# A hybrid decoder layer on eight cores: weights stored piece by piece, one long run for each partition

### What is the reference?

```python
# x (16, 2048, 1024), mem (16, 256, 1024), w_in (1024, 2816), w_out (1024, 1024), w_mem_kv (1024, 512)
h = rms_norm(x, pre_norm_g)
a_u, a_v, sq, sk, sv, mq, z = jnp.split(h @ w_in, split_at, axis=-1)
y_a = chunked_spatial_gating(gelu(a_u), gelu(a_v), v_norm_g, v_norm_b, w_spatial, b_spatial)   # chunks of 128
y_b = sliding_window_attention(sq, sk, sv, attn_sinks, rel_bias)                               # window 128
mk, mv = jnp.split(rms_norm(mem, mem_norm_g) @ w_mem_kv, 2, axis=-1)
y_c = memory_cross_attention(mq, mk, mv)                                                       # 256 memory tokens
y = jnp.concatenate([y_a, y_b, y_c], axis=-1) * silu(z)
return x + rms_norm(y @ w_out, post_norm_g)
```

### What was edited?

The host stores every weight piece as a tensor of its own with 128 rows, in which row p holds the eight blocks of that piece for partition p one after another. In SBUF each piece has a tile of its own in the same order, and each load moves one run for each partition. `win_cols` finds the tile and column for a matmul. The pieces, their order, the semaphores and the computation stay.

```diff
-    win_d = din("win", [D, INW])
-    wout_d = din("wout", [D, D])
-    wmem_d = din("wmem", [D, 512])
+    win_d = [din(f"win{j}", [P, 8 * (c1 - c0)]) for j, (c0, c1) in enumerate(PIECES)]
+    wout_d = [din(f"wout{h}", [P, 4096]) for h in range(2)]
+    wmem_d = din("wmem", [P, 4096])
...
-    win_bf = sb("win_bf", [P, 8, INW], BF16)
-    wout_bf = sb("wout_bf", [P, 8, D], BF16)
+    win_bf = [sb(f"win_bf{j}", [P, 8, c1 - c0], BF16) for j, (c0, c1) in enumerate(PIECES)]
+    wout_bf = ring("wout_bf", [P, 8, 512], BF16, 2)
...
-    win_v = win_d.rearrange("(k p) c -> p k c", p=P)
+    def win_cols(k, col, n):
+        for j, (c0, c1) in enumerate(PIECES):
+            if c0 <= col < c1:
+                return win_bf[j][:, k, col - c0:col - c0 + n]
...
-                r = q.matmul(out=o[:], lhsT=win_bf[:, k, col:col + P], rhs=hT[s % 2][:, k, :], start=(k == 0), stop=(k == 7))
+                r = q.matmul(out=o[:], lhsT=win_cols(k, col, P), rhs=hT[s % 2][:, k, :], start=(k == 0), stop=(k == 7))
...
-            c0, c1 = PIECES[j]
-            q.dma_start(out=win_bf[:, :, c0:c1], in_=win_v[:, :, c0:c1]).then_inc(d_win[j], 16)
+            q.dma_start(out=win_bf[j][:].rearrange("p k c -> p (k c)"), in_=win_d[j]).then_inc(d_win[j], 16)
...
-            q.dma_start(out=wout_bf[:, :, hs], in_=wout_v[:, :, hs]).then_inc(d_wout[h], 16)
+            q.dma_start(out=wout_bf[h][:].rearrange("p k c -> p (k c)"), in_=wout_d[h]).then_inc(d_wout[h], 16)
...
-        q.dma_start(out=wmem_bf[:], in_=wmem_v).then_inc(d_wmem, 16)
+        q.dma_start(out=wmem_bf[:].rearrange("p k c -> p (k c)"), in_=wmem_d).then_inc(d_wmem, 16)
...
+    rows = lambda a: f(np.asarray(a, dtype=np.float32).reshape(8, P, -1).transpose(1, 0, 2).reshape(P, -1))
+    for j, (c0, c1) in enumerate(PIECES):
+        d[f"win{j}"] = rows(w[:, cols[c0:c1]])
+    for h in range(2):
+        d[f"wout{h}"] = rows(np.asarray(w_out)[0][:, h * 512:(h + 1) * 512])
+    d["wmem"] = rows(np.asarray(w_mem_kv)[0])
```

More of the change, by code:

```diff
@@ L204, in build_program @@
         sem("g_ones"))
-    win_v = win_d.rearrange("(k p) c -> p k c", p=P)
-    wout_v = wout_d.rearrange("(k p) c -> p k c", p=P)
-    wmem_v = wmem_d.rearrange("(k p) c -> p k c", p=P)
+    def win_cols(k, col, n):
+        for j, (c0, c1) in enumerate(PIECES):
+            if c0 <= col < c1:
+                return win_bf[j][:, k, col - c0:col - c0 + n]
     def xa_tile(ja):
@@ L321, in gate_values @@
             for k in range(8):
-                r = q.matmul(out=o[:], lhsT=hT[s % 2][:, k, t * P:(t + 1) * P], rhs=win_bf[:, k, C_V:C_V + 512],
+                r = q.matmul(out=o[:], lhsT=hT[s % 2][:, k, t * P:(t + 1) * P], rhs=win_cols(k, C_V, 512),
                              start=(k == 0), stop=(k == 7))
@@ L331, in window_v @@
                     r = q.matmul(out=o[:, t * P:(t + 1) * P], lhsT=hT[s % 2][:, k, t * P:(t + 1) * P],
-                                 rhs=win_bf[:, k, C_SV:C_SV + P], start=(k == 0), stop=(k == 7))
+                                 rhs=win_cols(k, C_SV, P), start=(k == 0), stop=(k == 7))
             r.then_inc(p_pj, 1)
@@ L482, in out_project @@
             for k in range(8):
-                r = q.matmul(out=o[:], lhsT=yT[n % 3][:, k, :], rhs=wout_bf[:, k, half * 512:(half + 1) * 512],
+                r = q.matmul(out=o[:], lhsT=yT[n % 3][:, k, :], rhs=wout_bf[half][:, k, :],
                              start=(k == 0), stop=(k == 7))
@@ L1050, in load_wout @@
         def load_wout(h):
-            hs = slice(h * 512, (h + 1) * 512)
-            q.dma_start(out=wout_bf[:, :, hs], in_=wout_v[:, :, hs]).then_inc(d_wout[h], 16)
+            q.dma_start(out=wout_bf[h][:].rearrange("p k c -> p (k c)"), in_=wout_d[h]).then_inc(d_wout[h], 16)
         def v_tiles(groups):
@@ L1153, in _prep_shared @@
     d = {}
-    d["win"] = f(w[:, cols])
-    d["wout"] = f(np.asarray(w_out)[0])
-    d["wmem"] = f(np.asarray(w_mem_kv)[0])
+    rows = lambda a: f(np.asarray(a, dtype=np.float32).reshape(8, P, -1).transpose(1, 0, 2).reshape(P, -1))
[4 more added lines that the diff above has]
+    d["wmem"] = rows(np.asarray(w_mem_kv)[0])
     d["gpre"] = f(np.asarray(pre_norm_g)[0].reshape(8, P).T)
```

### What did one profiled run look like?

How to read it: one execution, slowest core, us unless ns; L and a number is a source line. 1 busy time by engine, 2 the same in 40 slices (tenths; PEclk the granted TensorE clock), 3 DMA queues, 4 the chain that set the end, 5 groups by cost and what they waited for, 6 DMA issues and landing times.

```text
span 564.9 us, 11827 instructions; the slowest of 8 cores (560.1 to 564.9 us)
## 1 busy us (share of the span) xinstructions
PE 507.3 (90%) x3224; PEld 245.7 (44%) x3224; DVE 357.7 (63%) x990; ACT 353.4 (63%) x591; POOL 170.4 (30%) x289
## 2 busy tenths in 40 slices
PE   1689798799999999999999999999999999998673
PEld 1343473444454445444454445444544445443231
DVE  1440754478567865685678745785668668676664
ACT  4152616779667866786667867795678647585310
POOL 3630520234223421333124422342134214241321
PEclk9998989899999999999999999999999999999887
DMA  8999994444533454465445554345435322323233
GB/s 186 187 222 262 167 212 75 94 132 120 141 102 89 130 135 104 118 132 132 130 120 133 123 132 126 70 128 142 116 95 132 95 76 75 113 75 114 74 113 112
DMA packets 52082, 71.10 MB, mean 126 GB/s; under 512 B 28977, under 2 KB 38321, under 8 KB 52018
## 3 DMA queue, kind: packets, MB, share of 16 engines
q1 hardware_dynamic: 41042, 59.34, 38.2%
q0 software_dynamic: 10976, 11.01, 12.8%
HBM read 56.18 MB, written 16.78 MB: 129 GB/s over the span
## 4 chain that ended last, share of the span: by engine, by line
PE 61%; issue 11%; ACT 11%; DVE 9%; POOL 3%; DMA 2%; DVEq 0%; ACTq 0%; SPq 0%; POOLq 0%
PE bk L315 29%; PE bk L483 15%; PE bk L322 6%; DVE sb_vhat L804 3%; PE bk L409 2%; PE bk L331 2%; ACT L646 2%; ACT sb_junk L589 2%; DVE sb_tO L878 2%; DMA sb_xa<-x 2%; POOL sb_rs L1027 2%; ACT L602 1%; ACT sb_junk L668 1%; DVE sb_xs L762 1%; PE bk L452 1%
## 5 line engine op out<-in xcount | busy, mean ns | idle before, releaser
L315 PE MATMUL bk<-sb_hT,sb_win_bf 128*128 128x512 bf16 x1088 | 259.8, 384 | 4.1 <-DVE sb_hT L772 3.2
L315 PEld LDWEIGHTS bk<-sb_hT,sb_win_bf 128*128 128x128 bf16 x1088 | 100.6, 99 | 113.4 <-issue 14.1
L483 PE MATMUL bk<-sb_wout_bf,sb_yT 128*128 128x512 bf16 x512 | 125.2, 389 | 7.4 <-DVE sb_yT L867 4.4
L483 PEld LDWEIGHTS bk<-sb_wout_bf,sb_yT 128*128 128x128 bf16 x512 | 48.2, 99 | 69.7 <-issue 20.7
L878 DVE TENSOR_TENSOR sb_tO<-bk,sb_gpost 128x512 f32<-128x512 f32 x64 | 43.6, 686 | 46.9 <-ACT sb_junk L668 46.3
L1035 POOL TENSOR_TENSOR sb_yT<-sb_tA,sb_gu 128x512 bf16<-128x512 f32 x32 | 50.1, 1565 | 75.5 <-DVE sb_tA L823 69.2
L668 ACT ACTIVATE sb_junk<-bk 128x512 bf16<-128x512 f32 x64 | 38.2, 597 | 50.4 <-PE bk L483 47.2
L322 PE MATMUL bk<-sb_win_bf,sb_hT 128*128 128x512 bf16 x256 | 60.1, 380 | 0.0
L884 DVE SCALAR_TENSOR_TENSOR sb_xd<-sb_tO,sb_r,sb_xd 128x1024 f32<-128x1024 f32 x32 | 41.8, 1308 | 23.6 <-POOL sb_r L1048 21.5
L1043 POOL TENSOR_SCALAR sb_r<-sb_ss 128x1 f32<-128x1 f32 x32 | 10.9, 340 | 113.4 <-ACT sb_junk L668 113.3
L833 DVE TENSOR_TENSOR sb_E<-sb_E,sb_EBT 128x512 bf16<-128x512 f32 (+1 forms) x64 | 44.8, 741 | 0.1
(11 more groups left out here) (87 smaller groups left out, 607.6 us busy)
## 6 DMA issues: line engine op xcount, KB each, us to landing
sb_xd<-x SPq DMA_DIRECT2D x32, 512.0 KB, 4.3
out<-sb_xd SPq DMA_DIRECT2D x32, 512.0 KB, 3.3
sb_xa<-x SPq DMA_DIRECT2D x28, 512.0 KB, 5.7
sb_win_bf<-win POOLq DMA_DIRECT2D x4, 1024.0 KB, 32.6
sb_xa<-x POOLq DMA_DIRECT2D x4, 512.0 KB, 16.2
sb_xa<-mem SPq DMA_DIRECT2D x4, 512.0 KB, 9.4
sb_wout_bf<-wout POOLq DMA_DIRECT2D x2, 1024.0 KB, 17.2
sb_wmem_bf<-wmem POOLq DMA_DIRECT2D x1, 1024.0 KB, 29.5
```

The source lines that it names most:

```text
L315: r = q.matmul(out=o[:], lhsT=win_bf[:, k, col:col + P], rhs=hT[s % 2][:, k, :], start=(k == 0), stop=(k == 7))
L483: r = q.matmul(out=o[:], lhsT=yT[n % 3][:, k, :], rhs=wout_bf[:, k, half * 512:(half + 1) * 512], start=(k == 0), stop=(k == 7))
```

### What were the times without the change?

| what | value |
|---|---|
| time, median of 3 runs | 566.75 us (566.19 to 567.59) |
| profiled execution, its own time | 566.39 us |
| span in the profile, slowest core (core 1) | 564.9 us |
| spans of the eight cores | 560.1 to 564.9 us |
| TensorE busy | 507.3 us (90%) |
| VectorE, ScalarE, GpSimd busy | 357.7, 353.4, 170.4 us |
| GpSimd's DMA queue | 10,976 packets, 11.01 MB, 12.8% of 16 engines' span |
| SyncE's DMA queue | 41,042 packets, 59.34 MB, 38.2% |
| landing of a 512-column weight piece, median | 32.6 us from issue |

### What did the forecast say?

The prediction took the kernel as TensorE-bound after the start. At the start, x 0.6 us sooner to 4.0 us later, less 2 us absorbed, left -0.6 to +2 us, middle about +0.7: 567.4 us, within 564.2 to 571.5.

### Did it help?

New time over old: 1.0077, so slower.

The changed kernel takes 570.25 us (median) against 566.36 us in the same runs; the ratio is 1.0077, with a 95% interval of 1.0053 to 1.0102. Ratios are taken over the fast executions alone, without the few in which a whole die was slow at a lower granted clock, so they can differ a little from the quotient of the medians (1.0069 here). The kernel is slower, clear of the noise, but by less than the 2% from which a change counts here. The profiled execution took 571.6 us against 566.39, and its slowest core (core 2) spans 570.1 us against 564.9: 5.2 us more, where the medians differ by 3.9 us.

What follows compares the result with a forecast made beforehand.

Steps and rivals of the forecast that it cites:

- The prediction's sum: Kernel start: x 0.6 us sooner to 4.0 us later, 2 us of delay absorbed; -0.6 to +2 us, middle +0.7.
- the wider range: Whole kernel time: forecast 567.4 us, within 564.2 to 571.5 us.
- faster weights: TensorE's waits for input weights, first 120 us: weights landing sooner save at most about 0.2 us directly.
- long runs take the larger turn from x: DMA engines at the start: 8 or 12 KB of weights read for each 4 KB row of x.
- An even split: DMA engines shared evenly: x gets 132 GB/s and needs 11.3 us in place of 7.3, 4.0 us more.
- the slack: VectorE after x lands, busy 6.38 of 8.1 us, mostly with earlier tiles: 2 us of a delay absorbed.
- that x was all the start waits for: Start: waits stay with the load of x's four first tiles until 12.1 us; first projection at 20.44 us.
- The strongest way to a slower end: Long runs take three quarters of the engines; x about 8 us late, 6 us after the slack, 573 us.

### Why was the prediction right in its time and wrong in its path?

The forecast was 567.4 us, within 564.2 to 571.5, and no change that counts. The medians went from 566.36 to 570.25 us, by the ratio 0.77% slower: inside the range, and less than counts as a change. That was luck in part. The prediction's sum ran from -0.6 to +2 us, and the 3.9 us measured lie outside it; only the wider range, which no term of the sum accounts for, held them. The loss came by a path that the sum did not have.

**The cause.** With the first two weight pieces in one run for each partition, the load of the pre-norm gains, 4 KB that stand behind four tiles of x in SyncE's queue, takes up to 15.9 us from issue to landing in place of at most 10.1, and VectorE cannot copy any of the first eight tiles into `hT`, the transposed input of the projection, without it. On the slowest core the gains took 15.5 us in place of 10.1, the first projection began at 25.61 us in place of 20.44, and the span grew by 5.2 us: as much as the start was later. With the gains alone loaded earlier, the changed kernel took 567.32 us, 0.9995 of the kernel before; with only the first two pieces in long runs, and every other weight as before, it took 571.81 us, 1.0063 of it. With only those two pieces in short runs and all others long, it took 568.34 us, 1.0021 of it, so most of the loss went with them.

**Right for the slowest core: weights were not what the kernel waited for.** The prediction gave faster weights at most 0.2 us, read from the slowest core. Other cores waited up to 2.1 us for a piece, 0.7 us in the mean; after the change none does. The slowest cores need the same 544.5 us from the first projection to the end in both kernels. But what a faster start would meet was left out: with the gains loaded early in the kernel before, TensorE waited 3.6 us for weights in the mean over the cores (6.7 us on one), and the time stayed (567.27 us, 0.9994).

**Right: long runs take the larger turn from x.** An even split was to delay x by 4.0 us. On the four cores where the weights were issued early (5.0 to 5.4 us) the fourth tile was squared at 13.5 to 15.1 us, against 11.6 to 12.2 us on all cores of the kernel before (14.40 against 12.23 us on the slowest), so it came some 2 us late, 2.3 us in the mean of the four. The direction was right and the term was too large.

**Right in size on the slowest core, for x alone: the slack.** The prediction let 2 us of a delay be absorbed by VectorE, which is busy with earlier tiles in that stretch. With the gains loaded early in the changed kernel, the first projection began 6.1 us after the squaring of the fourth tile on every core; on the slowest core of the kernel before it began 8.2 us after it (12.23 to 20.44 us), so 2.1 us could be absorbed there. On other cores it was as little as 0.6 us. That the changed kernel with the early gains is as fast as the kernel before does not show that the later x is free: its first projection began 1.4 us later in the mean over the cores, and it then had no wait for weights.

**The step that failed: that x was all the start waits for.** The sum took the four tiles of x as the only thing in SyncE's queue that counts, and the slack from VectorE's work on earlier tiles, which was to go on while x is late. The gains stand behind those tiles. While VectorE waits for them it cannot work on the earlier tiles either: it was busy 1.49 us between 12.3 and 20.4 us in place of 6.38. So the slack was gone, and the lateness of a 4 KB load came through almost in full: on the slowest core the first copy into `hT` began at 19.08 us in place of 13.70, 5.4 us later, and the first projection 5.2 us later. In the kernel before the gains landed at most 1.3 us after the square of the fourth tile had begun, and the chain of the slowest core did not name them; but on three other cores VectorE waited 0.9 to 1.7 us for them, and the source showed the order of issue.

**The strongest way to a slower end** was that x would wait for nearly all of both pieces, 6 us after the slack, at 573 us. The loss was smaller (3.9 us by the medians, 5.2 us in the profiled execution), and the path was the gains and not x.

**Why the gains fall behind x by so much.** They are 128 rows of 32 bytes, which the trace counts as a packet each; spread evenly, that is eight on each of 16 DMA engines. The weight queue's packets took 10.2% of 16 engines' 570.1 us, 0.46 us each for 2,016 (0.105 us each for 10,976 before). Eight turns of one row against one run would be 3.7 us, and 0.8 us before: an estimate from these two numbers. On the four cores where the weights were issued early, 3.8 to 5.3 us were measured from the start of the fourth tile's square to the landing of the gains, and 0.3 to 1.3 us before. With the first two pieces in runs half as long their packets took 0.25 us each on the slowest core; eight turns are an estimated 2.0 us, 1.4 to 2.9 us were measured, and the kernel then took 566.38 us, 0.9999 of the kernel before. So an account by turns fits three lengths of run; the order of the packets on a single engine is not shown. The Trainium skill, page "DMA: Bandwidth & Descriptors", section "Queues, rings and completion order", says that a DMA engine goes round the queues packet by packet. The trace agrees in kind: the weight queue counted one packet for each run (2,016 in place of 10,976), and the delay followed the length of the run.

### What carries over to other kernels?

When runs of a bulk load are made longer, look at what shares the DMA engines on another queue, above all at loads of many tiny rows: by the estimate above each of their rows waits for one long run. A small tensor that the first compute needs is worth moving ahead of the big tiles in its queue. With the long runs its place decided some 4 to 5 us (ratios 1.0077 and 0.9995 to the kernel before); with the short runs it decided nothing that shows (0.9994). A fifth less time in the DMA engines for ten loads gained nothing that shows even then (0.9995). To read the start, take every wait of the first consumer, also those that the chain of the kernel before does not name.

### What did the runs show of the hardware?

- A longer run makes a load cheaper for its own queue: 10,976 packets to 2,016, 12.8% to 10.2% of the engines' span, a 1 MB piece landing in 19.4 us in place of 32.6 us on the slowest core, with the issue of a piece of the input weights on GpSimd at 0.55 to 0.79 us in place of 0.91 to 1.13 us there. None of it made the kernel faster, even with the gains out of the way (0.9995).
- In one execution of the changed kernel the same 4 KB load took 14.0 to 15.9 us on four cores and 8.6 to 9.7 us on the other four. What went with it was half a microsecond to one in the issue of the weights, at 5.0 to 5.4 us against 5.9 to 6.0 us. It is not the whole condition: with only the first two pieces in long runs, two cores issued them at 6.0 us, and the load took 12.3 us on one and 8.4 us on the other.
- A tiny load may not be free for what stands behind it: with the gains ahead of x in the kernel before, x's fourth tile was squared at 12.5 to 14.5 us in place of 11.6 to 12.2 us (one execution of each), and the time stayed (0.9994).
